# Final layer norm of a MoE decoder step: expert-pair rows summed by accumulating transfers from GpSimd

### Which function is being tuned?

```python
h1 = layer_norm(DN_ALPHA * x + mix, ln1_g, ln1_b)
f = _hier_moe(h1, ...)          # two experts per token, weighted and added
return layer_norm(DN_ALPHA * h1 + f, ln2_g, ln2_b)
```

### What does the change do?

The loads bring only the first row of each pair. When a chunk has landed, GpSimd issues a second transfer that reads the second rows from `pair_d` and adds them to the tile in SBUF. The sums on VectorE and TensorE, and TensorE's 14 filler matmuls ahead of them, are gone; all later passes read the sum from SBUF.

```diff
--- before.py
+++ after.py
@@ -266,7 +266,8 @@
         s_ys = [sem(f"s_ys{i}") for i in range(2)]
         s_gb2 = sem("s_gb2")
         s_yp = [sem(f"s_yp{c}") for c in range(CH)]
-        s_zero, s_ysum, s_vsum, s_root = (sem(n) for n in ("s_zero", "s_ysum", "s_vsum", "s_root"))
+        s_zero, s_root = sem("s_zero"), sem("s_root")
+        s_ysum = [sem(f"s_ysum{c}") for c in range(CH)]
         s_f1, s_mean2, s_sq2, s_std2, s_fo = (sem(n) for n in ("s_f1", "s_mean2", "s_sq2", "s_std2", "s_fo"))
         s_out = sem("s_out")
 
@@ -277,23 +278,15 @@
                                                            ("o_tp", "o_xgt", "o_gu", "o_sil", "o_at", "o_y", "o_yd"))
 
         block = ctx.enter_context(nc.Block())
-
-        OWN_SUM = (0, 1, 4, 8)
-        PE_SUM = [c for c in range(CH) if c not in OWN_SUM]
+        pr = pair_d.rearrange("(k n) d -> n k d", k=2)
 
         def row_sum(c):
 
-            if c in OWN_SUM:
-                return YP[c][:, 0, :]
-            j = PE_SUM.index(c)
-            return PS[:, 1024 * (j % 4):1024 * (j % 4) + 1024]
+            return YP[c][:, 0, :]
 
         def summed(eng, c):
 
-            if c in PE_SUM:
-                eng.wait_ge(s_ysum, PE_SUM.index(c) + 1)
-            else:
-                eng.wait_ge(s_vsum, OWN_SUM.index(c) + 1)
+            eng.wait_ge(s_ysum[c], 16)
 
         def overflow(eng):
 
@@ -670,11 +663,10 @@
 
             sp.wait_ge(s_ys[0], 16 * (NE // 2))
             sp.wait_ge(s_ys[1], 16 * (NE // 2))
-            pr = pair_d.rearrange("(k n) d -> n k d", k=2)
 
             sp.wait_ge(s_y, NE)
             for c in range(CH):
-                sp.dma_start(YP[c][0:rows(c), :, :], pr[c * P:c * P + rows(c), :, :]).then_inc(s_yp[c], 16)
+                sp.dma_start(YP[c][0:rows(c), 0, :], pr[c * P:c * P + rows(c), 0, :]).then_inc(s_yp[c], 16)
             for c in range(CH):
                 sp.wait_ge(s_fo, c + 1)
                 sp.dma_start(O["y"][c * P:c * P + rows(c), :], RF[c][0:rows(c), :]).then_inc(s_out, 16)
@@ -1046,19 +1038,6 @@
                     last.then_inc(o_y, 1)
             with pe.Else():
                 pe.nop()
-
-            pe.wait_ge(s_yd, 2 * NE)
-            busy(bank(6), 14)
-            for j, c in enumerate(PE_SUM):
-                m = rows(c)
-                pe.wait_ge(s_yp[c], 16)
-                if j >= 4:
-                    pe.wait_ge(s_f1, PE_SUM[j - 4] + 1)
-                for n in range(2):
-                    o = row_sum(c)[0:m, 512 * n:512 * n + 512]
-                    mm(o, ident[0:m, 0:m], YP[c][0:m, 0, 512 * n:512 * n + 512], True, False)
-                    last = mm(o, ident[0:m, 0:m], YP[c][0:m, 1, 512 * n:512 * n + 512], False, True)
-                last.then_inc(s_ysum, 1)
 
 
         @block.scalar
@@ -1673,15 +1652,7 @@
             dve.wait_ge(s_gb2, 32)
             step(V_.tensor_scalar(GB2[:, 0, :], GB2[:, 0, :], ALPHA / 2, None, ALU.mult))
 
-            def own_sum(c):
-                dve.wait_ge(s_yp[c], 16)
-                y = YP[c][0:rows(c)]
-                V_.tensor_tensor(y[:, 0, :], y[:, 0, :], y[:, 1, :], ALU.add).then_inc(s_vsum, 1)
-
-            own_sum(0)
             for c in range(CH):
-                if c + 1 in OWN_SUM:
-                    own_sum(c + 1)
                 normalised(c)
 
 
@@ -1814,6 +1785,10 @@
             with pool.Else():
                 pool.nop()
 
+            for c in range(CH):
+                pool.wait_ge(s_yp[c], 16)
+                G.dma_start(YP[c][0:rows(c), 0, :], pr[c * P:c * P + rows(c), 1, :], accum_op=ALU.add).then_inc(s_ysum[c], 16)
+
 
 _OUT = {"y": (TOK, D), "kT": (D_A, SEQ), "v": (SEQ, D_A), "uT": (D_B, PB), "kmT": (D_C, N_MEM), "vm": (N_MEM, D_C),
         "win_k_s": (DB, WB, D_A), "win_v_s": (DB, WB, D_A), "poolT_s": (P, 2 * DB, PB)}
```

### What did one profiled run look like?

One profiled execution on the slowest core, in us unless ns is written; L12 is line 12 of the kernel. 1 busy time (PEld: TensorE's weight loads), 2 busy tenths in 40 slices (PEclk: granted clock), 3 DMA queues, 4 the chain that ended last, 5 costly groups with the idle time before them and its releaser, 6 DMA issues.

```text
span 976.7 us, 13588 instructions
## 1 busy us (share of the span) xinstructions
PE 914.4 (94%) x5214; PEld 651.7 (67%) x5214; DVE 569.8 (58%) x1104; ACT 390.4 (40%) x747; POOL 229.5 (23%) x138
## 2 busy tenths in 40 slices
PE   6999999988998999878999998999999999999984
PEld 6999888964555554546888866666666666666531
DVE  6302021027665656475787677786877777777438
ACT  5202011014655555465110152646455555546236
POOL 0000000079100000021000003265555646464200
PEclk9999999998999999996999997999999999999987
DMA  9999999378977747526756536999999999996286
GB/s 355 310 344 362 348 355 359 128 294 254 331 284 270 265 162 262 174 88 245 256 177 233 195 126 219 315 358 369 358 350 357 348 361 368 370 367 264 77 314 229
DMA packets 54850, 273.52 MB, mean 280 GB/s; under 512 B 13984, under 2 KB 16544, under 8 KB 39680
## 3 DMA queue, kind: packets, MB, share of 16 engines
q1 hardware_dynamic: 46016, 247.97, 70.7%
q0 software_dynamic: 8768, 24.66, 7.1%
HBM read 256.33 MB, written 95.30 MB: 360 GB/s over the span
## 4 chain that ended last, share of the span: by engine, by line
PE 83%; DVE 8%; ACT 4%; issue 3%; DMA 2%; SPq 0%; DVEq 0%; ACTq 0%; POOLq 0%
PE psum L689 76%; PE psum L748 4%; PE psum L979 2%; ACT back L1088 2%; ACT back L521 1%; DVE back L1308 1%; DMA middle<-pair_d 1%; DVE stats L1289 1%; PE psum L892 1%; DVE front L1316 1%; DVE front L1318 1%; PE psum L1002 1%; DVE back L1284 0%; DMA back<-w_in 0%; DMA pair_d<-front,back 0%
## 5 line engine op out<-in xcount | busy, mean ns | idle before, releaser
L1783 POOL DMA_INDIRECT pair_d<-front,back x32 | 134.7, 4209 | 152.7 <-DVE front L1585 152.7
L689 PE MATMUL psum<-back,front 128*64 128x128 f32 (+1 forms) x904 | 152.2, 362 | 5.5 <-ACT back L521 4.6
L689 PEld LDWEIGHTS psum<-back,front 128*64 128x64 f32 (+1 forms) x904 | 71.5, 149 | 61.5 <-issue 51.8
L689 PE MATMUL psum<-gu_high,xg_high 128*112 128x512 f32 x256 | 103.4, 404 | 2.3 <-DVE xg_low L1570 2.3
L689 PE MATMUL psum<-x_high,w_high 128*128 128x352 f32 x288 | 94.2, 327 | 8.3 <-DVE w_low L377 8.3
L689 PE MATMUL psum<-gu_high,xg_low 128*112 128x512 f32 x256 | 100.9, 394 | 0.0
L689 PE MATMUL psum<-gu_low,xg_high 128*112 128x512 f32 x256 | 100.7, 394 | 0.0
L689 PE MATMUL psum<-x_low,w_high 128*128 128x352 f32 x288 | 93.5, 325 | 0.0
L689 PE MATMUL psum<-x_high,w_low 128*128 128x352 f32 x288 | 93.4, 324 | 0.0
L1585 DVE SCALAR_TENSOR_TENSOR front<-psum,back 112x512 f32<-112x512 f32 x64 | 45.1, 747 | 68.8 <-PE psum L689 68.8
L689 PE MATMUL psum<-front 64*128 64x256 f32 (+5 forms) x320 | 77.7, 517 | 3.5 <-DVE stats L1284 2.7
(11 more groups left out here) (220 smaller groups left out, 1723.3 us busy)
## 6 DMA issues: line engine op xcount, KB each, us to landing
back<-w_gu SPq DMA_DIRECT2D x32, 1024.0 KB, 14.2
out_win_k_s<-cache_win_k SPq DMA_DIRECT2D x16, 2044.0 KB, 13.2
out_win_v_s<-cache_win_v SPq DMA_DIRECT2D x16, 2044.0 KB, 12.7
back<-w_down SPq DMA_DIRECT2D x25, 1024.0 KB, 12.9
front<-w_gu SPq DMA_DIRECT2D x16, 1024.0 KB, 11.9
middle<-w_gu SPq DMA_DIRECT2D x16, 1024.0 KB
back<-winkT SPq DMA_DIRECT2D x8, 1792.0 KB, 8.1
back<-cache_win_v SPq DMA_DIRECT2D x8, 1024.0 KB, 7.1
```

The lines of the kernel that those rows point to most:

```text
L689: return nc.tensor.matmul(out, lhsT, rhs, start=start, stop=stop, skip_group_check=True)
L1783: G.indirect_dma_start(pair_d, bass.IndirectOffsetOnAxis(ap=IDX[0:CAP, NE + e:NE + e + 1], axis=0), YS[e % 2][0:CAP, :], None, bounds_chec ...
```

### How long did it take before?

| | |
|---|---|
| median of three runs | 977.32 us |
| profiled execution, its own time | 978.47 us |
| its span on the core | 976.7 us |
| busy shares of the span: PE, DVE, ACT, POOL | 94%, 58%, 40%, 23% |
| last scatter issued | 928.65 us |
| moved by DMA from 935 to 940 us and from 940 to 945 us | 411 GB/s each |
| TensorE busy from 943.15 to 963.6 us with sums; granted clock from 945 to 950 us | 0.57 |
| the last row of the chain of waits | VectorE's second pass of chunk 8, from 973.04 us |

### What did the forecast say?

The prediction took VectorE as the last stage's bound, with ScalarE just ahead; 7.7 us won less 6.4 us later start gained 1.3 us, and 2.5 us for GpSimd made +1.2 us on 977.3, so 978.5 us, range 970 to 990.

### Did it help?

The edit cost 0.72% of the run time.

| | before | after |
|---|---|---|
| median of four runs | 976.70 us | 983.76 us |
| ratio of the two, 95% interval | | 1.0072 (1.0049 to 1.0096) |
| profiled execution, its own time | 978.47 us | 985.92 us |
| its span | 976.7 us | 984.1 us |
| first load issued | 932.60 us | 934.13 us |

The kernel is slower by 0.72%, some 7 us. In the profiled executions the final stage is longer by 7.04 - 1.16 = 5.9 us. The other 1.5 us of the 7.4 between the spans arose before the stage: the first of the experts' gathers already starts at 598.5 us instead of 596.9.

The account below looks back on a forecast made before the run.

Parts of the forecast that it names:

- GpSimd being held up: Last stage: transfers not issued before VectorE's two-SBUF-input passes come late; one refill costs up to 6 us, put at 2.5 us.
- The late start: Before the first chunk: half-size load, GpSimd issue, adding transfer's landing; sum ready at 945.7 instead of 939.33, 6.4 us later.
- 8 us: First chunk: estimated landing time of the adding transfer among other loads, against 10.8 us median for gathers beside weight loads.
- The time won by dropping the sums: Last stage: VectorE's later sums and the wait for TensorE's slow first sums vanish, saving all 7.7 us.
- worst case: Last stage: an adding transfer moves at a quarter of the plain rate, so supply binds and 990 us is possible.

### Why was the prediction right in direction and too small in size?

The main cause of the slowdown is that a transfer that adds holds the DMA engines twice as long per byte as a plain one. With nothing but adds in flight the engines were full (share 1.07) at 211 GB/s, with plain loads they were full at 414. With the second rows fetched by plain copies and not added, at the same places and behind the same waits, the kernel took 976.25 us (ratio to before 0.9981); with the adds it took 983.76 us (ratio 1.0072).

That the kernel got slower, as forecast, was partly luck. Without the 2.5 us put on GpSimd being held up, which the runs don't show, the prediction's sum would have said faster by 1.3 us. Two errors had opposite signs: that cost was not there, and a larger one, supply, was left out of the sum.

- **The late start: right.** The prediction said that the first sum, which now needs two transfers one behind the other and an issue by GpSimd, would be ready 6.4 us later. From the first load's issue to VectorE's first pass of the norm it took 16.8 us instead of 9.7, so 7.0 us more. Most of it, 4.8 us, is the two-step order: with plain second copies the start was already at 14.6 us. The share of the adding is 2.2 us. The first add landed 8.9 us after the end of its issue, for which the prediction had put 8 us. Its company matters too: with all loads in before it and only other adds in flight, it landed 5.7 us after its issue began, not 9.9.
- **The time won by dropping the sums: this step failed.** The prediction took the full 7.7 us, since VectorE would run nine chunks at 2.71 us without a break. That would be so if the sums arrived in time: with no second rows at all VectorE needed 24.3 us for the nine, 7.7 us less than the 32.0 before, and with plain second copies 24.6. But with the adds it needed 30.8 us, so only 1.2 us was won. What was missing is a term for supply, worked out per chunk: 0.52 MB added at 211 GB/s is 2.5 us of full engines, and 0.52 MB stored (or, early on, loaded) at 411 GB/s is another 1.3 us. Their sum, 3.8 us, is the interval at which ScalarE started six of the eight chunks behind the first, each time after about 1 us of waiting. The prediction had named a slow adding rate only as its worst case, at a quarter of the plain rate; it is half, and already at half supply binds. The stores' part was seen by holding them back: VectorE then needed 26.4 us, though the stores themselves then ended later, and the kernel took 981.44 us (ratio 1.0033).
- **GpSimd held up by VectorE, 2.5 us: wrong.** The prediction carried over from the expert loop, where a scatter of GpSimd takes 4.5 us while VectorE subtracts two SBUF tiles. In the final stage the issues took 0.81 to 0.99 us, and the three that overlapped in part with a two-input pass of VectorE were no longer than the others; a plain copy issued wholly inside such a pass took 0.53 us, as little as with VectorE idle. The Trainium skill, "SBUF — State Buffer", section "Who interferes with whom", says that a VectorE instruction with two SBUF inputs contends with a GpSimd instruction that reads SBUF, and not with one that only writes it. The traces agree as far as they go: the scatters and the direct transfers behave differently beside two-input passes. The scatters take their row numbers from an SBUF tile and the direct transfers don't, but VectorE's operation differs too, and no run here separates the two.

The terms add up: +7.0 us for the start, -1.2 us for the pace and nothing for GpSimd are +5.9 us in the final stage, the norm (from unrounded terms). The medians differ by 7.1 us, the profiled spans by 7.4, of which 1.5 us arose before the stage. The difference of the medians holds such scatter too: in 17 later executions the kernel before had a median of 978.03 us, not 976.70. The forecast was +1.2 us, on the slower side as it came out, and 983.76 us lies in the range of 970 to 990, but the size was off by the supply.

The ratio of the two rates here, 414 to 211 GB/s, is 1.96. The Trainium skill, "Collectives: The Full Stack", section "The bandwidth ceiling: the fold count and why AG ≠ RS ≠ AR", gives a reason for such a factor in collectives between cores: the transfer of a ReduceScatter has two source reads for one write, and the rate of the copying AllGather over its own is 1.93 there. The ratio here is close to that; that the second read is the cause was not tested here.

### What carries over to other kernels?

An add inside a transfer takes the sum off the compute engines but is not free: for float32 rows like these, added from HBM to SBUF, count its bytes twice against the DMA engines, and check the sum of all traffic per tile against the time that the consuming engine takes per tile. One would expect it to pay where the DMA engines have idle time; here in the kernel before they were full, or nearly, from 935 to 960 us, and half idle only after that. And the first tile pays the whole latency of the chained pair, so a kernel that takes sums off the engines in this way might leave the first chunks on them. Neither variant was run.

### What was not expected of the hardware?

- Float32 adds from HBM to SBUF fill the 16 DMA engines at 211 GB/s, plain loads at 411 to 414.
- Issuing an adding transfer of 512 KB keeps GpSimd busy for 0.85 to 0.99 us, a plain one of the same shape for 0.53 to 0.60 us. When nine adds are issued back to back, the later issues take up to 3.7 us each, with VectorE idle, which may be a wait for room in the queue; this was not tested.
- TensorE, with nothing left to do after the last expert, is at a granted clock of 0.50 (the 1.2 GHz level) from 935 us to the end. It costs nothing here, since TensorE does no work there.
